# HGRN second pass: GpSimd multiplies the bf16 queries of the scores in place of VectorE

## The chip, the cores and the metric

One Trainium2 chip, eight cores, one program on all of them. Each core works on its own slice of the batch (one prompt sequence of 2048 tokens and 16 decode sequences of 8 tokens) and no core talks to another. The metric is the device time in microseconds of the slowest core. Before the change three runs gave 1015.0, 1015.06 and 1019.75 us, median 1015.06 us.

## The reference, cut to what matters

A layer projects the normed input, runs two recurrent mixers side by side (an mLSTM and an HGRN2), and projects their joined output. The change is in HGRN2, which for each of 8 heads (128 key channels, 128 value channels) computes chunk by chunk:

```python
logf = jnp.log(lbf + (1.0 - lbf) * jax.nn.sigmoid(fl))
kh = (1.0 - lbf) * jax.nn.sigmoid(-fl)
qs = jax.nn.silu(qh.astype(f32))
...
b = jnp.cumsum(fc, 2)
A = jnp.einsum('bhtk,bhsk,bhtsk->bhts', qc, kc, D)            # D = exp(b_t - b_s), causal
o = jnp.einsum('bhts,bhsv->bhtv', A, vc) + jnp.einsum('bhtk,bhkv->bhtv', qc * jnp.exp(b), S)
kd = kc * jnp.exp(b[:, :, -1:] - b)
S_new = jnp.exp(b[:, :, -1])[..., None] * S + jnp.einsum('bhsk,bhsv->bhkv', kd, vc)
```

The kernel writes `D` as a product: queries times `exp(b)` and keys times `exp(-b)`, both in bf16, so that the scores `A` are one matmul of the two. The queries times `exp(b)` times a decay of the tile, in f32, go against the state `S`.

## The kernel before, in words

The tokens of a core are worked off in two passes: pass 0 has 8 tiles of 128 prompt tokens, pass 1 has the other 8 and a ninth tile with the 128 decode tokens (16 sequences of 8). Each pass has three stages: HGRN, mLSTM, output projection. The change touches the HGRN stage of pass 1 alone, 486 to about 753 us of the profiled span.

In pass 1 a head's columns are cut into three units of 384 (tiles 0 to 2, 3 to 5, 6 to 8). The program text of each engine is written by hand as a loop over heads `h` and steps `s` 0 to 7, and that text is the order of its queue. Semaphores join the queues; a wait names an event of another engine's chain (`v_chain` for VectorE, `g_chain` for GpSimd and so on).

What a head's queries go through:

- ScalarE writes `A3` = exp of the summed log decays (f32, L1104), `Rt` = exp of the tile decays (L1111), and `QS` = silu of the projected queries (bf16, L1080).
- `qmod` on VectorE (L1677) writes `QM[h%2] = QS * A3` in bf16, 384 columns a call, three calls a head. TensorE's score matmuls (L767, L768, and L795 for the decode tile) read it; VectorE's copy into `QpH` (L1724) reads its last 128 columns.
- `decays` on GpSimd (L1973) writes `QMf[h%2] = A3 * Rt` in f32, four calls a head; `qmodf` on GpSimd (L1983) multiplies it with `QS`, in three calls of 384, 384 and 256 columns. TensorE reads it in the output matmuls (L787).
- `A3` and `QS` of the next head may be written only when both products have read them (waits in `logf` and `query` on ScalarE).

Other work on the same queues that the prediction speaks of: `kmod` on VectorE (`KM`, L1666); the masks `ATsb` (L1686), which TensorE waits for ahead of each output matmul (L782); the state update `SG` (L1695); `hs_add` on VectorE and `hs_decay` on GpSimd (`Sst`, L1737 and L2011), after which SyncE stores the decode state of a head (`sSo`) and loads the next (`sS`), which ScalarE casts into `Sb` (L1189) for TensorE (L805); `squares` and `normed` on GpSimd (`SQ` L1992, `On` L2003); and `load_w`, the weight loads, which GpSimd issues (`s_wr<-w_seq`, L1935), two blocks of 128 columns a call. TensorE's projections (L690) read `wr`.

At the start of an HGRN stage GpSimd's queue is: `decays` of head 0, `qmodf` of its units, then `load_w` 5 to 9. Load 5 brings the blocks of `z` of head 0 and `f` of head 1. TensorE works meanwhile on the value tokens (L736), and then needs the `z` block.

## Time and profile before

| | value |
|---|---|
| median of 3 runs | 1015.06 us |
| profiled execution, its time | 1013.06 us |
| its span, slowest core (core 4) | 1011.5 us |
| spans of the cores | 1002.3 to 1011.5 us |
| TensorE busy | 862.4 us (85%) |
| VectorE busy | 622.4 us (62%) |
| ScalarE busy | 512.4 us (51%) |
| GpSimd busy | 442.7 us (44%) |

Busy shares are averages over stages with different limits. The chain that ended last is followed back from the last instruction, at each step to what released it; what stands on it set the end. In a timeline a bracket such as `[1.67 <-ACT s_QS L1080]` is the idle time of the engine ahead of that row and what ended it. Times are from the start of the span of the core named, and of core 4 where none is named.

### The profile page before, as it was taken

To read this page: it belongs to the slowest core of one execution; us is meant where nothing else is said; L and a number is where in the kernel's file an instruction comes from. 1 tells how busy PE (TensorE), PEld (TensorE's weight loads), DVE (VectorE), ACT (ScalarE), POOL (GpSimd) and SP (SyncE) were. 2 spreads that over 40 slices of the span, in tenths; PEclk is the share of its full clock that TensorE was granted. 3 is DMA by queue.
4 is the path that set the end of the run, shared out by engine and by line. 5 is a ranking of instruction groups with operands and counts; after the bars stand their busy time and mean duration, and the time that the engine had idled before them with its cause. 6 is when DMAs were issued, how large, how long until landed. Compare 5 with 4: busy or idle time off the path is not lost.

```text
span 1011.5 us, 21921 instructions; the slowest of 8 cores (1002.3 to 1011.5 us)
## 1 busy us (share of the span) xinstructions
PE 862.4 (85%) x5312; PEld 478.3 (47%) x5358; DVE 622.4 (62%) x1422; ACT 512.4 (51%) x982; POOL 442.7 (44%) x636
## 2 busy tenths in 40 slices
PE   3789999998769788769998889989885699888996
PEld 2336554554445343335445556655543455554443
DVE  4325577776367565448525778777745378888435
ACT  3444456656256453136446666667634464554042
POOL 5032344444303544511033666676641357777500
PEclk9899899999989998999999999999998699998899
DMA  9384133222126652464335444445441755633844
GB/s 223 51 161 72 23 55 51 43 43 43 22 30 96 100 90 42 126 190 171 127 64 84 106 109 108 105 113 129 108 126 33 144 149 152 173 126 111 191 148 167
DMA packets 78803, 106.32 MB, mean 105 GB/s; under 512 B 4731, under 2 KB 63739, under 8 KB 78558
## 3 DMA queue, kind: packets, MB, share of 16 engines
q0 software_dynamic: 16960, 39.85, 25.0%
q1 hardware_dynamic: 61726, 65.08, 20.5%
q8 instruction: 53, 0.87, 0.4%
q14 instruction: 64, 0.52, 0.2%
HBM read 117.78 MB, written 26.98 MB: 143 GB/s over the span
## 4 chain that ended last, share of the span: by engine, by line
PE 57%; DVE 12%; issue 12%; ACT 7%; DMA 5%; POOL 5%; DVEq 1%; ACTq 0%; POOLq 0%; SPq 0%
PE bank L690 23%; PE bank L671 11%; PE bank L736 4%; PE bank L787 2%; DVE s_KM L1666 2%; DMA s_xtH<-x 2%; PE bank L473 1%; ACT s_Sb L1189 1%; PE bank L722 1%; POOL s_hn L2108 1%; PE bank L515 1%; POOL s_XA L2120 1%; PE bank L545 1%; DVE s_st L1479 1%; PE bank L586 1%
## 5 line engine op out<-in xcount | busy, mean ns | idle before, releaser
L690 PE MATMUL bank<-s_xnT,s_wr 128*128 128x384 bf16 (+1 forms) x1889 | 398.1, 359 | 29.9 <-ACT s_QS L1080 11.6
L690 PEld LDWEIGHTS bank<-s_xnT,s_wr 128*128 128x128 bf16 x1920 | 181.9, 100 | 184.8 <-issue 56.8
L1695 DVE SCALAR_TENSOR_TENSOR s_SG<-s_SG,s_Rt,bank 128x128 f32<-128x128 f32 x128 | 43.8, 342 | 103.3 <-PE bank L768 79.0
L1992 POOL TENSOR_TENSOR s_SQ<-s_Oh 128x384 bf16<-128x384 f32 (+1 forms) x40 | 39.5, 987 | 95.9 <-ACT s_Oh L1163 71.8
L1973 POOL TENSOR_TENSOR s_QMf<-s_A,s_Rt 128x256 f32<-128x256 f32 x64 | 38.8, 636 | 95.0 <-ACT s_Rt L1111 95.0
L2120 POOL TENSOR_TENSOR s_XA<-s_t1t,s_zb 128x384 bf16<-128x384 f32 (+1 forms) x40 | 39.6, 1009 | 69.0 <-DVE s_t1t L1524 69.0
L1935 POOL DMA_DIRECT2D s_wr<-w_seq x60 | 35.4, 590 | 67.1 <-PE bank L690 56.0
L1640 DVE TENSOR_TENSOR_SCAN s_AC<-s_msk,s_A 128x384 f32<-128x384 bf16 (+1 forms) x40 | 45.2, 1149 | 30.1 <-ACT s_A L1098 30.1
L1297 ACT ACTIVATE s_junk<-s_Y 128x512 bf16<-128x512 f32 x34 | 21.4, 630 | 75.4 <-POOLq L315 46.9
L736 PE MATMUL bank<-s_wr,s_xnT 128*128 128x512 bf16 x272 | 59.0, 379 | 0.0
L1666 DVE SCALAR_TENSOR_TENSOR s_KM<-s_A,s_AC 128x384 bf16<-128x384 f32 (+1 forms) x40 | 43.7, 1118 | 21.9 <-ACT s_AC L1118 21.9
L2003 POOL TENSOR_TENSOR s_On<-s_Oh,s_ssh 128x384 bf16<-128x384 f32 (+1 forms) x40 | 44.0, 1109 | 28.4 <-ACT s_ssh L1176 25.5
L1463 DVE SCALAR_TENSOR_TENSOR s_CF<-s_CF,s_DECb,bank 128x257 f32<-128x257 f32 x64 | 30.7, 479 | 40.9 <-PE bank L537 40.8
L787 PE MATMUL bank<-s_SG,s_QMf 128*128 128x128 f32 x240 | 54.2, 308 | 0.4
L2011 POOL TENSOR_TENSOR s_Sst<-s_Sst,s_P 128x256 f32<-128x256 f32 x64 | 49.9, 809 | 8.0 <-DVE s_Sst L1737 8.0
L1686 DVE TENSOR_TENSOR s_ATsb<-bank,s_cmask 128x128 bf16<-128x128 f32 x128 | 36.3, 283 | 24.1 <-PE bank L768 23.4
L1003 ACT ACTIVATE s_Cd<-s_CF,s_DECb 128x257 bf16<-128x257 f32 x60 | 30.9, 514 | 30.9 <-DVE s_CF L1463 28.9
L1983 POOL TENSOR_TENSOR s_QMf<-s_QS,s_QMf 128x512 f32<-128x512 bf16 (+2 forms) x40 | 45.2, 1148 | 0.6
L1014 ACT ACTIVATE s_numh<-bank 128x257 f32<-128x257 f32 x68 | 25.6, 383 | 37.1 <-PE bank L548 22.5
L2131 POOL TENSOR_TENSOR s_Cst<-s_Cst,s_DECb 128x256 f32<-128x256 f32 x64 | 39.9, 653 | 9.4 <-DMA s_Cst<-sC 9.4
L787 PEld LDWEIGHTS bank<-s_SG,s_QMf 128*128 128x128 f32 x240 | 36.9, 194 | 11.6 <-issue 1.4
L736 PEld LDWEIGHTS bank<-s_wr,s_xnT 128*128 128x128 bf16 x272 | 26.6, 98 | 32.0
(273 smaller groups left out, 1900.9 us busy)
## 6 DMA issues: line engine op xcount, KB each, us to landing
s_wr<-w_seq POOLq DMA_DIRECT2D x60, 512.0 KB, 6.9
s_Y<-x SPq DMA_DIRECT2D x17, 512.0 KB, 7.3
y<-s_Y SPq DMA_DIRECT2D x17, 512.0 KB, 2.7
s_Sst<-sS SPq DMA_DIRECT2D x16, 512.0 KB, 6.0
sSo<-s_Sst SPq DMA_DIRECT2D x16, 512.0 KB, 4.1
s_Cst<-sC SPq DMA_DIRECT2D x16, 512.0 KB, 4.4
sCo<-s_Cst SPq DMA_DIRECT2D x16, 512.0 KB, 3.0
s_xtO<-x SPq DMA_DIRECT2D x9, 512.0 KB, 4.7
```

What stands on the lines that cost most here:

```text
L671: m = e.matmul(banks[b][:, :], lhsT=src_[:, kc % 8, i * 128:(i + 1) * 128], rhs=wo[:, (kc + 8) % 16, :], start=kc == 0, stop=kc == 15)
L690: m = e.matmul(banks[b][:, 0:n], lhsT=wr[:, slot, k, :], rhs=xnT[:, k, c0:c0 + n], start=k == 0, stop=k == 7)
L736: m = e.matmul(banks[b][:, :], lhsT=xnT[:, k, i * 128:(i + 1) * 128], rhs=wr[:, s0_:s0_ + 4, k, :], start=k == 0, stop=k == 7)
L787: m = e.matmul(banks[bo][:, oc], lhsT=QMf[h % 2][:, cs], rhs=SG[:, h, :], start=False, stop=True)
L1640: e.tensor_tensor_scan(out=AC[:, c0:c0 + n], data0=msk64[:, c0:c0 + n], data1=A3[:, c0:c0 + n], initial=0.0, op0=ALU.mult, op1=ALU.add).th ...
L1666: e.scalar_tensor_tensor(out=KM[h % 2][:, c0:c0 + n], in0=A1[:, c0:c0 + n], scalar=1.0, in1=AC[:, c0:c0 + n], op0=ALU.add, op1=ALU.mult).t ...
L1695: e.scalar_tensor_tensor(out=SG[:, h, :], in0=SG[:, h, :], scalar=Rt[h % 2][:, i:i + 1], in1=banks[ringU.of("u", p, h, i)][:, 0:128], op0= ...
L1983: e.tensor_tensor(out=QMf[h % 2][:, c0:c0 + n], in0=QS[:, c0:c0 + n], in1=QMf[h % 2][:, c0:c0 + n], op=ALU.mult).then_inc(*g_chain.up(p, h ...
L2003: e.tensor_tensor(out=On[u % 2][:, 0:t1 - t0, :], in0=Oh[:, o:o + t1 - t0, :], in1=ssh[:, h % 2, t0:t1].unsqueeze(2).to_broadcast([128, t1 ...
L2011: m = e.tensor_tensor(out=Sst[hf][:, b0:b0 + 2, :], in0=Sst[hf][:, b0:b0 + 2, :], in1=P16[h % 2][:, 8 * hf + b0:8 * hf + b0 + 2].unsqueeze ...
L2120: m = e.tensor_tensor(out=XA[:, 2 * h + c, c0:c0 + n], in0=tv[:, c, :], in1=zv[:, c, :], op=ALU.mult)
L2131: m = e.tensor_tensor(out=Cst[gi % 3][:, b_, :], in0=Cst[gi % 3][:, b_, :], in1=DECb[:, h, 8 + 4 * g + b_:9 + 4 * g + b_].to_broadcast([12 ...
```

## The change

In pass 1 the product `QM = QS * A3` leaves VectorE's queue (24 instructions: three units of eight heads) and is put into GpSimd's, each one directly ahead of the `qmodf` of the same unit. Pass 0 is as it was. Every wait on `QM` of pass 1 now names GpSimd's chain. Operands, shapes and buffers are the same.

```diff
+        def qm_at(p, h, u):
+            return (g_chain if p == 1 else v_chain).at(p, h, "QM", u)
...
-                e.wait_ge(*v_chain.at(p, h, "QM", u))
+                e.wait_ge(*qm_at(p, h, u))
...
                     hs_add(h - 1, 0)
                     hs_add(h - 1, 1)
-                    qmod(1, h, 2)
...
                     squares(1, h, 0)
-                    if h < 7:
-                        qmod(1, h + 1, 0)
                     hs_q(h)
...
-                    if h < 7:
-                        qmod(1, h + 1, 1)
                     squares(1, h, 1)
...
                     kmod(p, 0, u)
-                    qmod(p, 0, u)
+                    if p == 0:
+                        qmod(p, 0, u)
...
+            def qmod(p, h, u):
+                c0, n, t0, t1 = units(p)[u]
+                e.wait_ge(*a_chain.at(p, h, "q", u))
+                e.wait_ge(*a_chain.at(p, h, "Ep"))
+                if h > 1:
+                    e.wait_ge(*(p_hs.at(h - 2, "at") if t1 == 9 else p_tile.at(p, h - 2, t1 - 1, "at")))
+                    if t1 == 9:
+                        e.wait_ge(*v_hs.at(h - 2, "Qp"))
+                e.tensor_tensor(out=QM[h % 2][:, c0:c0 + n], in0=QS[:, c0:c0 + n], in1=A3[:, c0:c0 + n], op=ALU.mult
+                                ).then_inc(*g_chain.up(p, h, "QM", u))
+
             def qmodf(p, h, u):
+                if p == 1:
+                    qmod(p, h, u)
```

The same replacement of the wait stands in `scores` on TensorE, `query` and `logf` on ScalarE and `hs_q` on VectorE.

GpSimd's queue at the start of the HGRN stage of pass 1, before and then after. `QMf0` is the f32 product of head 0, `QM0` the bf16 one, `wr` the weights.

```order
L2018 MEMSET s_QpH 128x2176
L1973 TENSOR_TENSOR s_QMf0<-s_A3,s_Rt0 128x256 x4
L1983 TENSOR_TENSOR s_QMf0<-s_QS,s_QMf0 128x384 x2
L1983 TENSOR_TENSOR s_QMf0<-s_QS,s_QMf0 128x256
L1935 DMA s_wr<-w_seq 128x2048 x6
```

After the change (lines are numbered anew, so L1995 is `qmodf` and L1985 the moved `qmod`):

```order
L1972 TENSOR_TENSOR s_QMf0<-s_A3,s_Rt0 128x256 x4
L1985 TENSOR_TENSOR s_QM0<-s_QS,s_A3 128x384
L1995 TENSOR_TENSOR s_QMf0<-s_QS,s_QMf0 128x384
L1985 TENSOR_TENSOR s_QM0<-s_QS,s_A3 128x384
L1995 TENSOR_TENSOR s_QMf0<-s_QS,s_QMf0 128x384
L1985 TENSOR_TENSOR s_QM0<-s_QS,s_A3 128x384
L1995 TENSOR_TENSOR s_QMf0<-s_QS,s_QMf0 128x256
L1934 DMA s_wr<-w_seq 128x2048 x6
```

Three products now stand ahead of the first weight load of the stage.

GpSimd's queue from the end of a head to the start of the next, here from head 6 to 7 (heads 0 to 5 are alike), before the change. `SQ` are the squares of the outputs, `Sst` the decode states.

```order
L1935 DMA s_wr<-w_seq 128x2048
L1983 TENSOR_TENSOR s_QMf1<-s_QS,s_QMf1 128x384
L1992 TENSOR_TENSOR s_SQ<-s_Oh 128x384
L1983 TENSOR_TENSOR s_QMf1<-s_QS,s_QMf1 128x384
L1983 TENSOR_TENSOR s_QMf1<-s_QS,s_QMf1 128x256
L1992 TENSOR_TENSOR s_SQ<-s_Oh 128x384
L2011 TENSOR_TENSOR s_Sst0<-s_Sst0,s_P160 128x256 x4
```

The same place after the change:

```order
L1934 DMA s_wr<-w_seq 128x2048
L1985 TENSOR_TENSOR s_QM1<-s_QS,s_A3 128x384
L1995 TENSOR_TENSOR s_QMf1<-s_QS,s_QMf1 128x384
L2004 TENSOR_TENSOR s_SQ<-s_Oh 128x384
L1985 TENSOR_TENSOR s_QM1<-s_QS,s_A3 128x384
L1995 TENSOR_TENSOR s_QMf1<-s_QS,s_QMf1 128x384
L1985 TENSOR_TENSOR s_QM1<-s_QS,s_A3 128x384
L1995 TENSOR_TENSOR s_QMf1<-s_QS,s_QMf1 128x256
L2004 TENSOR_TENSOR s_SQ<-s_Oh 128x384
```

One product has come in ahead of the middle squares and two behind them, ahead of the last squares and the decode state.

VectorE's queue at the start of head 7, before the change. `SG` is the state update and `ATsb` the masked scores of a tile.

```order
L1666 SCALAR_TENSOR_TENSOR s_KM1<-s_A1,s_AC 128x384
L1737 TENSOR_TENSOR s_Sst0<-s_Sst0,bank6 128x512
L1737 TENSOR_TENSOR s_Sst0<-s_Sst0,bank0 128x512
L1677 TENSOR_TENSOR s_QM1<-s_QS,s_A3 128x384
L1695 SCALAR_TENSOR_TENSOR s_SG<-s_SG,s_Rt1,bank3 128x128
L1686 TENSOR_TENSOR s_ATsb1<-bank3,s_cmask 128x128
```

The same place after the change:

```order
L1669 SCALAR_TENSOR_TENSOR s_KM1<-s_A1,s_AC 128x384
L1740 TENSOR_TENSOR s_Sst0<-s_Sst0,bank6 128x512
L1740 TENSOR_TENSOR s_Sst0<-s_Sst0,bank0 128x512
L1698 SCALAR_TENSOR_TENSOR s_SG<-s_SG,s_Rt1,bank3 128x128
L1689 TENSOR_TENSOR s_ATsb1<-bank3,s_cmask 128x128
```

The state update and the mask of tile 1 now follow the decode additions directly.

## Rows read from the trace of the kernel before

**Rows 1.** The page: shares of the chain that ended last, by engine.
```profile
PE 57%; DVE 12%; issue 12%; ACT 7%; DMA 5%; POOL 5%; DVEq 1%; ACTq 0%; POOLq 0%; SPq 0%
```

**Rows 2.** One head: start:end, length, busy PE, PEld, DVE, ACT, POOL, clock, DMA, GB/s.
```profile
559.30:587.30 28.00, 25.29 (x202) 16.43 (x202) 21.75 (x53) 18.62 (x36) 18.87 (x23) 1.00 0.50 116
...
671.80:699.90 28.10, 25.27 (x201) 16.51 (x201) 21.97 (x53) 18.68 (x36) 18.87 (x23) 1.00 0.52 116
```

**Rows 3.** Timeline, TensorE, head from 615.4: start, us, instruction, idle before.
```profile
625.93 0.22 PE L782 MATMUL bank<-s_vtok,s_ATsb 128*128 128x128 bf16 x1 [0.69 <-DVE s_ATsb L1686]
...
633.29 1.46 PE L690 MATMUL bank<-s_xnT,s_wr 128*128 128x384 bf16 x8 [1.67 <-ACT s_QS L1080]
```

**Rows 4.** Timeline, VectorE, the same head.
```profile
617.28 0.89 DVE L1677 TENSOR_TENSOR s_QM<-s_QS,s_A 128x384 bf16<-128x384 bf16 x1
618.81 0.35 DVE L1695 SCALAR_TENSOR_TENSOR s_SG<-s_SG,s_Rt,bank 128x128 f32<-128x128 f32 x1 [0.64 <-ACT s_A L1071]
```

**Rows 5.** Single lines, 486 to 760: count, duration ns min/median/max, starts.
```profile
L1677 DVE TENSOR_TENSOR s_QM<-s_QS,s_A x24: 545/618/1269, 515.4 to 730.4; 128x384 bf16<-128x384 bf16 x24
L1983 POOL TENSOR_TENSOR s_QMf<-s_QS,s_QMf x24: 915/1117/1235, 516.1 to 725.0; 128x384 f32<-128x384 bf16 x16, 128x256 f32<-128x256 bf16 x8
L1992 POOL TENSOR_TENSOR s_SQ<-s_Oh x24: 816/827/1239, 548.9 to 753.0; 128x384 bf16<-128x384 f32 x24
L1666 DVE SCALAR_TENSOR_TENSOR s_KM<-s_A,s_AC x24: 547/700/1269, 514.7 to 728.7; 128x384 bf16<-128x384 f32 x24
```

**Rows 6.** Timeline, GpSimd, end of that head and start of the next.
```profile
638.55 0.82 POOL L1992 TENSOR_TENSOR s_SQ<-s_Oh 128x384 bf16<-128x384 f32 x1 [1.62 <-ACT s_Oh L1163]
639.33 2.31 POOL L1983 TENSOR_TENSOR s_QMf<-s_QS,s_QMf 128x384 f32<-128x384 bf16 x2
645.18 0.83 POOL L1992 TENSOR_TENSOR s_SQ<-s_Oh 128x384 bf16<-128x384 f32 x1 [3.53 <-DVE s_Sst L1737]
```

**Rows 7.** Timeline, GpSimd, start of the stage of pass 1.
```profile
516.10 3.19 POOL L1983 TENSOR_TENSOR s_QMf<-s_QS,s_QMf 128x384 f32<-128x384 bf16 x3
519.24 1.70 POOL L1935 DMA_DIRECT2D s_wr<-w_seq  x3
```

**Rows 8.** Line L1935, window 519 to 519.6: the first of these loads alone.
```profile
DMA to landing us min/median/max: 6.5/6.5/6.5
```

**Rows 9.** Chain that ended last: start, us, what. Pass 1, then pass 0.
```profile
526.87 3.92 PE bank L690 x24
...
60.80 6.95 DMA s_wr<-w_seq
67.75 0.46 issue
68.21 1.69 PE bank L690 x7
```

**Rows 10.** Core 2 in pass 0: timeline of TensorE, and a 1 us stretch.
```profile
69.37 5.08 PE L690 MATMUL bank<-s_xnT,s_wr 128*128 128x512 bf16 x15 [2.27 <-DMA s_wr<-w_seq]
...
71.00:72.00 1.00, 1.00 (x4) 0.42 (x3) 0.00 (x0) 0.25 (x1) 0.00 (x0) 0.50 1.12 172
```

**Rows 11.** Timelines, start of head 7: VectorE, then TensorE, then ScalarE.
```profile
730.39 0.89 DVE L1677 TENSOR_TENSOR s_QM<-s_QS,s_A 128x384 bf16<-128x384 bf16 x1
731.20 0.34 DVE L1695 SCALAR_TENSOR_TENSOR s_SG<-s_SG,s_Rt,bank 128x128 f32<-128x128 f32 x1
...
731.88 0.27 PE L782 MATMUL bank<-s_vtok,s_ATsb 128*128 128x128 bf16 x1 [0.99 <-DVE s_ATsb L1686]
...
725.71 1.06 ACT L1189 ACTIVATE s_Sb<-s_Sst 128x1024 bf16<-128x1024 f32 x1 [0.40 <-DMA s_Sst<-sS]
```

**Rows 12.** Stretches of 1 us around it, columns as in rows 2.
```profile
731.00:732.00 1.00, 0.12 (x1) 0.10 (x1) 1.00 (x4) 0.00 (x0) 1.00 (x2) 0.71 0.26 74
732.00:733.00 1.00, 1.00 (x6) 0.70 (x5) 1.00 (x3) 0.67 (x1) 1.00 (x3) 0.50 0.00 0
...
738.00:739.00 1.00, 1.00 (x11) 0.74 (x9) 0.00 (x0) 0.17 (x1) 0.00 (x0) 0.88 0.95 209
```

More of the change, by code:

```diff
@@ L1078, in query @@
                     e.wait_ge(*g_chain.at(p, h - 1, "QMf", u))
-                    e.wait_ge(*v_chain.at(p, h - 1, "QM", u))
+                    e.wait_ge(*qm_at(p, h - 1, u))
                 e.activation(out=QS[:, c0:c0 + n], in_=banks[ringD.of("hq", p, h, u)][:, 0:n], func=AF.Silu).then_inc(*a_chain.up(p, h, "q", u))
@@ L1093, in logf @@
                 if h > 0:
-                    e.wait_ge(*v_chain.at(p, h - 1, "QM", u))
+                    e.wait_ge(*qm_at(p, h - 1, u))
                     e.wait_ge(*g_chain.at(p, h - 1, "QMf", u))
@@ L1722, in hs_q @@
                     e.wait_ge(*p_hs.at(h - 1, "o"))
-                e.wait_ge(*v_chain.at(1, h, "QM", 2))
+                e.wait_ge(*qm_at(1, h, 2))
                 e.tensor_copy(out=QpH[:].rearrange("p (b c) -> p b c", c=136)[:, :, 0:8],
```

## The prediction

> **What bounds the kernel now.** I read the chain of waits first, then a table of one-head stretches, then the timelines of TensorE, VectorE and GpSimd over one head, and last both ends of the stage. On the chain TensorE holds 57% of the span and VectorE 12% [rows 1]. The heads of the stage that the change touches take 28.0 and 28.1 us in the two rows shown (the first and the last of five heads, which fill 559.3 to 699.9, 28.1 us each), with TensorE busy about 25.3 us, VectorE 21.8 to 22.0 and GpSimd 18.9, all at the full clock of 2.4 GHz [rows 2]. So TensorE bounds a head, and VectorE can matter only where TensorE waits for it. In the head from 615.4 us the larger waits are 0.69 us for the mask of tile 3 and 1.67 us for ScalarE's queries [rows 3]. The mask stands behind two scans, the queries behind scans, centring and exponentials; no product `QM` is in either line, since VectorE stood idle between its last `QM` and them. The first thing to see is thus that the 24 products on VectorE are mostly not on the path.
>
> **What is removed.** A `QM` costs VectorE 0.545 us at its shortest, 0.618 in the median, 1.269 at most [rows 5]. In heads 1 to 6 the product of unit 2 ends at 618.17 and VectorE then idles 0.64 us before the state update at 618.81, which needs TensorE's matmuls of that tile [rows 4]: taking the product away lengthens an idle time. The other two stand in steps 6 and 7, where VectorE runs ahead of TensorE too. I cost these at nothing; the cover is TensorE's projections. If that cover were gone, 2 us a head would come back as gain.
>
> The one `QM` on the path is that of head 7. There are no `f`, `q`, `z` projections left to cover VectorE. The product starts at 730.39, the state update follows at 731.20, then the mask, and TensorE starts the output matmul at 731.88 after 0.99 us idle [rows 11]. Without the product update and mask come 731.20 - 730.39 = 0.81 us earlier, and TensorE has idle time for all of it. Gain 0.81 us; what is late next is the mask itself (0.2 us of idle stays). Bounds: nothing, if the state update is held by another wait, and 0.99 us, the whole hole.
>
> **What is added, in the heads.** Three products of 128 x 384 on GpSimd, bf16 times f32 to bf16. The trace has none of that form; the nearest are `QMf` (bf16 times f32 to f32), 0.915 us at its shortest and 1.235 at most, and `SQ` (f32 to bf16), 0.816 to 1.239 [rows 5]. I take 0.92 us, the row with the same inputs, and keep 0.82 and 1.24 as ends. The first new product fits into the 1.62 us that GpSimd idles before the middle squares. The other two follow: its last `QMf` of a head ends at 639.33 + 2.31 = 641.64, so the queue ends at 643.5 (at 1.24 us each: 644.1), and the next squares start at 645.18 after 3.53 us of idle, which leaves 1.1 to 1.7 us [rows 6]. The first scores of the next head need only unit 0, done before the middle squares of 638.55, and run when that head begins. Queued behind the new products stand the last squares, then the decay of the decode state, which starts the store and load of the next state; none of it moves. Cost: nothing, seven times.
>
> **What is added, at the start of the stage.** Here the order costs. GpSimd's three `QMf` of head 0 run 516.10 to 519.29 and the first weight load goes out at 519.24 [rows 7]; it lands 6.5 us later, at 525.74 [rows 8]. It carries the `z` block, and TensorE starts on it at 526.87 [rows 9]. In pass 0 the same load was late, and that chain shows the latency behind a landing: 67.75 to 68.21, 0.46 us [rows 9]. So the slack today is 526.87 - 525.74 - 0.46 = 0.67 us. Three products at 0.92 us put the load back 2.76 us, so TensorE stalls 2.76 - 0.67 = 2.1 us. With 0.82 us a product, and 0.4 us given back since VectorE's products no longer run beside GpSimd's, the delay is 2.1 and the stall 1.4; with 1.24 it is 3.7 and 3.0. Nothing returns it: all of head 0 waits for TensorE. Loads 6 and 7 are late by the same, but their blocks come up only in later steps of head 0. The other cores finish before or with core 4 (1002.3 to 1011.5 us), so its slack sets the sum. VectorE's queue gets shorter there, but it only waits for TensorE afterwards.
>
> Against the price of 0.92 us stands a rule of the Trainium skill (GPSIMD Engine Reference, § 4.1 Engine selection): elementwise work with two inputs belongs on VectorE, being about 2x slower on GpSimd. The trace has 0.915 against 0.545, 1.7x. At 2x a product would be an estimated 1.09 us, the delay 3.3 and the stall 2.6 us, and the sum 0.5 us higher than mine.
>
> GpSimd and VectorE also slow each other: `KM`, with two inputs in SBUF, takes 0.547 us at best and 1.269 at most [rows 5]. The skill (SBUF — State Buffer, § Who interferes with whom) has it that a VectorE instruction with two SBUF inputs and a GpSimd instruction that reads SBUF shut each other out completely. By that rule the two `KM` and the diagonal left beside the six products would add up to an estimated 3 x 0.55 us to GpSimd's queue, and my sum would rise by about 1.1 us. Against full exclusion speaks 516.10 to 519.29 itself: GpSimd's three products (at least 2.5 us alone) and three of VectorE's (1.65 us alone) fitted into 3.19 us [rows 7]. I keep the smaller price.
>
> **Sum.** +2.1 - 0.8 = +1.3 us. The profiled execution took 1013.06 us (span 1011.5), so it would take 1014.4. It lay 2.0 us under the median of the runs, 1015.06; on that the forecast is 1016.4 us.
>
> **The rivals.**
>
> *The clock falls at the new stall.* On core 2 in pass 0 a stall of 2.27 us at this very place was followed by half clock (1.2 GHz): 15 matmuls took 5.08 us and the stretch 71 to 72 was granted 0.50 [rows 10]; on core 4 seven took 1.69 us [rows 9]. That is 5.08 - 15 x 0.24 = 1.5 us. For: a stall of 2.1 us is close to it. Against: core 4 waited for its late load there too (the `issue` piece ends at 68.21) and kept its clock. Time: 1016.4 + 1.5 = 1017.9.
>
> *The clock stays up at head 7.* Now it falls at 731.4 and is back at 738.1 [rows 12], so 6.7 us run at half speed and 3.4 would be saved. The hole of 0.99 us just before is nearly gone in the changed kernel. Against: TensorE waits often around there anyway, ahead of the hole too. Time: 1016.4 - 3.4 = 1013.0.
>
> *The load stays hidden.* It could land quicker than 6.5 us. Against: in pass 0 it took 6.95 [rows 9]. Time: 1015.06 - 0.8 = 1014.3.
>
> *Slower: GpSimd becomes late at each head's end.* Its two products behind the middle squares have 645.18 - 641.64 = 3.5 us, so this decides from 1.77 us a product. Beyond it, the decay of the decode state, its store and its load come late, and ScalarE's cast for TensorE with them; in head 7 that load is already waited for 0.40 us [rows 11]. At 2.3 us a product (1.269 - 0.545 = 0.7 us of blocking on top, twice, on 0.92) the excess is 2 x 0.53 = 1.1 us over seven heads, 7.4 us: 1016.4 + 7.4 = 1023.8. Against: no row of this form is over 1.24 us.
>
> **How the numbers follow.** Forecast 0.60, clock fall at the stall 0.12, clock kept 0.12, load hidden 0.08, GpSimd late 0.08. 0.5% of 1015 us is 5.1 us, about what a measurement of this kernel can tell from no change. The first four lie inside it. Faster by over 0.5% needs kept clock and hidden load together with something more; I give that 0.06. Slower gets the last rival's 0.08 and 0.03 for a clock fall with a product at the dear end. That leaves 0.83 for no change. The range is 1012.0, below the kept clock, to 1019.5: clock fall (1017.9) with the dear end of the stall (+0.9) and some scatter. The forecast's own range is 1015 to 1018.
>
> **What would show it.** VectorE about 15 us less busy (24 times 0.618) and GpSimd 22 us more (24 times 0.92); the heads still 28.1 us; the first weight load of pass 1 near 3 us later after the start of the value tokens and TensorE waiting 1.4 to 3.0 us for it ahead of the `z` projection; TensorE's wait at tile 1 of head 7 down from 0.99 to about 0.2 us; no new wait for `QM` in the scores. I am wrong if a head becomes longer or shorter by over 0.3 us, or if the load shows no wait.

## The result and the profile after

The changed kernel took 1020.32 us in the median of 20 executions, the kernel before, run beside it on the same chip, 1013.38 us. The ratio of the comparable executions is 1.0051, with a 95% interval of 1.0029 to 1.0072: about 5 us slower (a few executions were disturbed, the highest took 1078.02 us, and the comparison leaves them out). On another chip the same pair gave 1.0023 [1.0010, 1.0037], 2.3 us slower. The forecast was 1.3 us slower, 1016.4 us. On its base of 1015.06 us the first ratio gives 1020.2 us, 0.7 us above the top of the stated range (1019.5) and at the edge of the 0.5% that was called no change; the second gives 1017.4 us, inside both. The profiled execution took 1017.73 us. Lines below 370 stand three lines lower than before (L690 is now L693, L782 is L785); GpSimd's new product is L1985, its old one L1995, its squares L2004, its state update L2023, the weight load L1934.

First the page of the profile: busy times by engine, then the chain that ended last by engine (compare [rows 1]).

```profile
PE 865.1 (85%) x5312; PEld 480.1 (47%) x5358; DVE 611.1 (60%) x1398; ACT 512.5 (50%) x982; POOL 459.2 (45%) x660
...
PE 54%; issue 13%; DVE 12%; ACT 8%; DMA 7%; POOL 5%; DVEq 1%; ACTq 0%; POOLq 0%; SPq 0%
```

The spans of four of the cores:

```profile
core 0: 1003.2 us, clock 0.949
core 1: 1011.9 us, clock 0.943
core 2: 1015.9 us, clock 0.944
...
core 4: 1004.7 us, clock 0.945
```

VectorE has 24 instructions fewer and 11.3 us less work (622.4 before), GpSimd 24 more and 16.5 us more (442.7 before). On the chain DMA has risen from 5% to 7%. And in both kernels the eight cores form two groups: four end near 1003 us and four near 1011. The later four are already later at the first value token of pass 1 (about 498 against 490 us), and the kernel's time is that of the last core. What a late core pays counts; what an early one pays doesn't.

**The start of the stage.** GpSimd on core 2, start, duration, instruction:

```profile
516.41 1.23 POOL L1985 TENSOR_TENSOR s_QM<-s_QS,s_A 128x384 bf16<-128x384 bf16 x1
517.61 1.23 POOL L1995 TENSOR_TENSOR s_QMf<-s_QS,s_QMf 128x384 f32<-128x384 bf16 x1
...
521.00 0.91 POOL L1985 TENSOR_TENSOR s_QM<-s_QS,s_A 128x384 bf16<-128x384 bf16 x1
521.87 0.68 POOL L1995 TENSOR_TENSOR s_QMf<-s_QS,s_QMf 128x256 f32<-128x256 bf16 x1
522.48 1.70 POOL L1934 DMA_DIRECT2D s_wr<-w_seq  x3
```

From the first product to the load it is 522.48 - 516.41 = 6.07 us; before, it was 519.24 - 516.10 = 3.14 us [rows 7]. Counted from the first product the load goes out 2.93 us later. Against TensorE's last value-token matmul, whose end it leads by 4.88 us on every core and led by 7.63 us before, it is 2.75 us later. What TensorE then shows, timelines of core 2 and of core 0:

```profile
529.55 5.74 PE L693 MATMUL bank<-s_xnT,s_wr 128*128 128x384 bf16 x24 [2.19 <-DMA s_wr<-w_seq]
...
521.88 4.06 PE L693 MATMUL bank<-s_xnT,s_wr 128*128 128x384 bf16 x24 [0.62 <-DMA s_wr<-w_seq]
```

And the landing of that one load, line L1934 in a window that holds it alone, core 2 and core 0 (before, core 4: 6.5 [rows 8]):

```profile
DMA to landing us min/median/max: 6.8/6.8/6.8
...
DMA to landing us min/median/max: 5.3/5.3/5.3
```

The 24 matmuls of `z` wait 2.19 us on the late core and 0.62 us on the early one, because the same transfer takes 6.8 us there and 5.3 us here. On core 2 they also take 5.74 us in place of 4.06: part of them ran at half clock, and that is another 1.68 us.

**Head 0.** TensorE on core 2, the eight matmuls after the wait for ScalarE's queries, in the kernel after and then before:

```profile
554.17 2.51 PE L693 MATMUL bank<-s_xnT,s_wr 128*128 128x384 bf16 x8 [1.67 <-ACT s_QS L1083]
```
```profile
552.96 1.46 PE L690 MATMUL bank<-s_xnT,s_wr 128*128 128x384 bf16 x8 [1.67 <-ACT s_QS L1080]
```

One-microsecond stretches around it, after and then before (columns as in [rows 2], the clock is third from the end):

```profile
553.00:554.00 1.00, 0.00 (x0) 0.00 (x0) 1.00 (x2) 0.99 (x3) 1.00 (x2) 1.00 0.00 0
554.00:555.00 1.00, 0.83 (x4) 0.50 (x5) 0.05 (x1) 0.87 (x3) 0.74 (x1) 0.71 0.00 0
555.00:556.00 1.00, 1.00 (x5) 0.48 (x4) 0.00 (x0) 0.00 (x0) 0.00 (x0) 0.50 0.00 0
```
```profile
553.00:554.00 1.00, 1.00 (x7) 0.61 (x8) 0.00 (x0) 0.67 (x2) 0.54 (x1) 1.00 0.00 0
```

The wait is the same 1.67 us in both kernels. Before, the clock stayed at 2.4 GHz; after, it fell to 1.2 GHz for some 3.4 us. So head 0 takes 29.6 us on six cores instead of 27.65, and core 7 has the fall one head later. On the two cores without the fall in head 0 it takes 27.9 us, 0.3 us more than before.

**Heads 1 to 5.** The matmul `hs_scores` issues once a head, so its starts give the heads' length; I call the start a head's marker. Core 2 after (L798), heads 1 and 6, and before (L795), the same:

```profile
580.86 0.22 PE L798 MATMUL bank<-s_QM,s_KM 128*128 128x128 bf16 x1
...
720.25 0.22 PE L798 MATMUL bank<-s_QM,s_KM 128*128 128x128 bf16 x1
```
```profile
577.92 0.22 PE L795 MATMUL bank<-s_QM,s_KM 128*128 128x128 bf16 x1
...
718.70 0.22 PE L795 MATMUL bank<-s_QM,s_KM 128*128 128x128 bf16 x1
```

139.39 us against 140.78 us over five heads: 27.88 against 28.16, each head 0.28 us shorter (0.25 in the mean over all cores). The waits of TensorE over three of these heads name the place; after, then before:

```profile
PE bank L693 <- ACT s_QS L1083: 5.0, 3, 1.7
PE bank L785 <- DVE s_ATsb L1689: 1.2, 3, 0.4
```
```profile
PE bank L690 <- ACT s_QS L1080: 5.0, 3, 1.7
PE bank L782 <- DVE s_ATsb L1686: 1.8, 3, 0.6
```

It is the mask of tile 3 (0.69 us in [rows 3]). How it got shorter is seen in the stretch ahead of it, core 1: GpSimd's state update, VectorE's diagonal `dg`, VectorE's scans and the mask's matmul; after, then before:

```profile
651.05 2.77 POOL L2023 TENSOR_TENSOR s_Sst<-s_Sst,s_P 128x256 f32<-128x256 f32 x4
...
652.62 0.74 DVE L1620 TENSOR_TENSOR s_dg<-s_identb,s_cwcol 128x512 bf16<-128x512 bf16 x1
...
656.20 2.24 DVE L1643 TENSOR_TENSOR_SCAN s_AC<-s_msk,s_A 128x384 f32<-128x384 bf16 x2 [0.67 <-ACT s_A L1101]
...
659.02 0.22 PE L785 MATMUL bank<-s_vtok,s_ATsb 128*128 128x128 bf16 x1 [0.38 <-DVE s_ATsb L1689]
```
```profile
641.88 3.09 POOL L2011 TENSOR_TENSOR s_Sst<-s_Sst,s_P 128x256 f32<-128x256 f32 x4
...
643.50 1.00 DVE L1617 TENSOR_TENSOR s_dg<-s_identb,s_cwcol 128x512 bf16<-128x512 bf16 x1
...
647.09 2.43 DVE L1640 TENSOR_TENSOR_SCAN s_AC<-s_msk,s_A 128x384 f32<-128x384 bf16 x2 [0.47 <-ACT s_A L1098]
...
650.10 0.22 PE L782 MATMUL bank<-s_vtok,s_ATsb 128*128 128x128 bf16 x1 [0.57 <-DVE s_ATsb L1686]
```

GpSimd's first group of updates takes 0.32 us less, and VectorE's diagonal beside its last update 0.26 us less. Behind the diagonal stand VectorE's decode additions, and behind these GpSimd's second group of updates: counted from the state update ahead of the diagonal (652.15 and 643.04) it starts 3.07 us later in place of 3.26. The two scans run beside that second group. They start 4.05 us later in both kernels and take 0.19 us less, and the wait for the mask is 0.57 - 0.38 = 0.19 us shorter, the very amount of the scans.

**Head 7**, core 4, as in [rows 11] and [rows 12]. VectorE, TensorE, and the clock:

```profile
724.12 0.34 DVE L1698 SCALAR_TENSOR_TENSOR s_SG<-s_SG,s_Rt,bank 128x128 f32<-128x128 f32 x1
...
724.81 0.22 PE L785 MATMUL bank<-s_vtok,s_ATsb 128*128 128x128 bf16 x1 [0.19 <-DVE s_ATsb L1689]
```
```profile
724.00:725.00 1.00, 0.81 (x5) 0.28 (x3) 0.90 (x4) 0.55 (x2) 1.00 (x2) 1.00 0.19 53
725.00:726.00 1.00, 0.78 (x7) 0.50 (x7) 1.00 (x3) 0.54 (x1) 1.00 (x3) 1.00 0.08 21
```

The hole of 0.99 us is 0.19 us, and the clock stays up. From head 6's marker to head 7's six cores take 24.3 us; before, seven took 26.1 to 26.6 and core 4 28.2. Cores 1 and 7 kept a fall there and took 25.5.

**The sum.** I measured three parts on every core: from the last value-token matmul to the first scores ("start"), from head 0's marker to head 7's ("heads"), and from there to the first matmul after the gate sums, which open the mLSTM stage ("end"). Means over eight cores of one profiled execution, good to about 0.05 us:

| | start | heads | end | sum against before |
|---|---|---|---|---|
| before | 5.41 | 194.99 | 44.16 | |
| after | 7.09 | 193.40 | 45.20 | +1.1 |
| after, second chip | 7.62 | 193.49 | 44.73 | +1.3 |

The start costs 1.7 to 2.2 us, the heads give 1.6 back although head 0 lost 1.9 on most cores, and the end gives some of that away again, by falls of the clock in the gate sums. On core 2, which set the time, the parts are +4.0 (start), -1.7 (heads) and +3.1 us (end), in all +5.4, against the means of before. Its span grew by 5.2 us; the time ahead of the stage (-3.0) and behind it (+2.9) differs too, and cancels.

### The profile page after: what moved, and what is told of

It reads as the page before. It is cut to its first block, busy times and chain, and to the rows that moved or that the text cites. A ratio compares the mean times of both kernels' runs of the same rounds, so it can differ in the third digit from the quotient of the medians.

```text
span 1015.9 us, 21921 instructions; the slowest of 8 cores (1000.1 to 1015.9 us)
## 1 busy us (share of the span) xinstructions
PE 865.1 (85%) x5312; PEld 480.1 (47%) x5358; DVE 611.1 (60%) x1398; ACT 512.5 (50%) x982; POOL 459.2 (45%) x660
## 4 chain that ended last, share of the span: by engine, by line
PE 54%; issue 13%; DVE 12%; ACT 8%; DMA 7%; POOL 5%; DVEq 1%; ACTq 0%; POOLq 0%; SPq 0%
PE bank L693 23%; PE bank L674 10%; PE bank L739 4%; PE bank L790 2%; DVE s_KM L1669 2%; DMA s_xtH<-x 2%; PE bank L476 2%; DMA s_Cst<-sC 1%; ACT s_Sb L1192 1%; DMA s_wr<-w_seq 1%; POOL s_hn L2120 1%; PE bank L725 1%; PE bank L518 1%; PE bank L808 1%; PE bank L548 1%
## 5 line engine op out<-in xcount | busy, mean ns | idle before, releaser
L693 PE MATMUL bank<-s_xnT,s_wr 128*128 128x384 bf16 (+1 forms) x1889 | 398.6, 359 | 35.4 <-ACT s_QS L1083 11.7
L693 PEld LDWEIGHTS bank<-s_xnT,s_wr 128*128 128x128 bf16 x1920 | 181.8, 100 | 190.5 <-issue 62.9
L2004 POOL TENSOR_TENSOR s_SQ<-s_Oh 128x384 bf16<-128x384 f32 (+1 forms) x40 | 39.0, 976 | 79.5 <-ACT s_Oh L1166 62.6
L1934 POOL DMA_DIRECT2D s_wr<-w_seq x60 | 35.4, 591 | 69.8 <-PE bank L693 61.5
L2015 POOL TENSOR_TENSOR s_On<-s_Oh,s_ssh 128x384 bf16<-128x384 f32 (+1 forms) x40 | 44.0, 1109 | 27.6 <-ACT s_ssh L1179 25.5
L1689 DVE TENSOR_TENSOR s_ATsb<-bank,s_cmask 128x128 bf16<-128x128 f32 x128 | 36.3, 283 | 29.9 <-PE bank L771 29.5
L2023 POOL TENSOR_TENSOR s_Sst<-s_Sst,s_P 128x256 f32<-128x256 f32 x64 | 47.7, 776 | 8.7 <-DVE s_Sst L1740 8.7
L1995 POOL TENSOR_TENSOR s_QMf<-s_QS,s_QMf 128x512 f32<-128x512 bf16 (+2 forms) x40 | 43.1, 1087 | 0.3
L1017 ACT ACTIVATE s_numh<-bank 128x257 f32<-128x257 f32 x68 | 25.5, 382 | 35.0 <-PE bank L551 25.5
L739 PEld LDWEIGHTS bank<-s_wr,s_xnT 128*128 128x128 bf16 x272 | 26.6, 98 | 32.0
```

The costliest lines, as they stand in the source:

```text
L693: m = e.matmul(banks[b][:, 0:n], lhsT=wr[:, slot, k, :], rhs=xnT[:, k, c0:c0 + n], start=k == 0, stop=k == 7)
L739: m = e.matmul(banks[b][:, :], lhsT=xnT[:, k, i * 128:(i + 1) * 128], rhs=wr[:, s0_:s0_ + 4, k, :], start=k == 0, stop=k == 7)
L1995: e.tensor_tensor(out=QMf[h % 2][:, c0:c0 + n], in0=QS[:, c0:c0 + n], in1=QMf[h % 2][:, c0:c0 + n], op=ALU.mult).then_inc(*g_chain.up(p, h ...
L2015: e.tensor_tensor(out=On[u % 2][:, 0:t1 - t0, :], in0=Oh[:, o:o + t1 - t0, :], in1=ssh[:, h % 2, t0:t1].unsqueeze(2).to_broadcast([128, t1 ...
L2023: m = e.tensor_tensor(out=Sst[hf][:, b0:b0 + 2, :], in0=Sst[hf][:, b0:b0 + 2, :], in1=P16[h % 2][:, 8 * hf + b0:8 * hf + b0 + 2].unsqueeze ...
```

## Experiments

Each was timed against the kernel before on the same chip. They came in four groups, each with its own runs of the kernel before: experiments 1, 2, 3 and 5; 4, 6, 7 and 8; 11 and 12; 9 and 10. The theory: the loss is all at the start of the stage (late load, late cores, and half clock behind the stall), the gain all in heads 1 to 7. The rivals: the products as such slow GpSimd and VectorE or the scores, or the difference is chance.

**1. The changed kernel once more.** No edit.

> The changed kernel once more, beside the three others of this call. Measured before: 0.5% slower than the kernel before (ratio 1.0051). Theory A (the late first weight load of the stage costs, the heads gain): the stall ahead of the z projection is 0.6 to 2.4 us on every core, larger on the cores that are late anyway, heads 1 to 6 are 27.9 us instead of 28.1, and the ratio lies between 1.002 and 1.007. Theory B (GpSimd is late in the heads): at least one head is longer than 28.1 us.

1.0023 [1.0010, 1.0037]. The `z` matmuls on the late cores 0 and 7 and on the early core 1, timelines of TensorE:

```profile
531.52 5.74 PE L693 MATMUL bank<-s_xnT,s_wr 128*128 128x384 bf16 x24 [2.50 <-DMA s_wr<-w_seq]
...
529.47 4.06 PE L693 MATMUL bank<-s_xnT,s_wr 128*128 128x384 bf16 x24 [1.93 <-DMA s_wr<-w_seq]
...
522.60 4.06 PE L693 MATMUL bank<-s_xnT,s_wr 128*128 128x384 bf16 x24 [0.47 <-DMA s_wr<-w_seq]
```

The late cores wait 1.93 to 2.61 us and three of four then take 5.74 us; the early ones wait 0.47 to 0.51 and keep their clock. From last value token to first scores it is 9.2 us on late cores and 6.1 on early ones, against 5.4 before. Head 0 takes 29.6 us on five cores, heads 1 to 5 27.9 us. The loss is no chance; the two intervals, [1.0029, 1.0072] and this one, share 1.0029 to 1.0037.

**2. Loads first, in the changed kernel.**

```diff
-                decays(p, 0)
+                if p == 1:
+                    load_w(p, 5)
+                decays(p, 0)
+                if p == 1:
+                    load_w(p, 6)
+                    load_w(p, 7)
                 for u in range(nu):
                     qmodf(p, 0, u)
-                for j in range(5, 10):
+                for j in range(8 if p == 1 else 5, 10):
                     load_w(p, j)
```

> The changed kernel with weight load 5 issued ahead of the decays and loads 6 and 7 ahead of the six products of head 0 in pass 1. Theory A: no core waits for a weight load ahead of the z projection, the fall of the clock in head 0 is gone with the stall, and what is left is the gain of the heads (0.25 us each) and of head 7 (0.8 to 2.1 us): 2 to 4 us faster than the kernel before, ratio 0.996 to 0.998. Theory B (the loss sits in the heads or at the end of the stage): still 2 to 5 us slower than before, ratio 1.002 to 1.005.

0.9987 [0.9976, 0.9998]. No wait for the load on any core, start 5.41 us, head 0 27.9 us. The loss of 2.3 us is gone and 1.3 us of gain stands in its place: the order of GpSimd's queue at this one place carried all of it (of the change of 3.6 us, 1.5 is what early loads give by themselves, experiment 3). A fall of the clock came up in head 1 on four cores (29.6 us), so it is not bound to head 0.

**3. Loads first, in the kernel before.** The same edit.

> The kernel before with the same earlier order of loads 5 to 7 in pass 1, products on VectorE as they were. Theory A: the load was never waited for here, so nothing changes: within 1 us, ratio 0.999 to 1.001, and run e1 is faster than this one by 2 to 4 us. Rival (an earlier load is worth something by itself): ratio under 0.998.

0.9985 [0.9974, 0.9996]. I had seen no wait to remove there, and the profile shows no part that changed (start 5.42, heads 194.81 us). The gain is small but its interval ends below 1, so the expected ratio of 0.999 to 1.001 was missed. So experiment 2 can't be read as the moved products' gain: the changed kernel with early loads is no faster than the kernel before with early loads.

**4. Loads first in both passes.** As experiment 2, with the condition true for pass 0 too.

> As e1, and the same earlier order of loads 5 to 7 in pass 0, where TensorE waited 1.8 to 2.3 us for load 5 on the late cores. Theory A: e1's gain and another 1 to 2.5 us: 3 to 6 us faster than before, ratio 0.994 to 0.997. Rival (the lateness of a core is made up elsewhere): the same as e1.

0.9980 [0.9963, 0.9996]. TensorE's wait for the load in pass 0 (2.27 us on core 2 [rows 10]) is gone on every core, and yet the time is that of experiment 2 within the intervals, and the cores are as late at the start of pass 1 as ever (489.7 to 498.1 us). The further gain of 1 to 2.5 us did not come; the rival had it right. Against experiment 2 the start of pass 0 is 1.0 us shorter in the mean over the cores, but its last value-token matmul comes 0.8 us later and the stretch from its gate sums to pass 1 takes 0.5 us longer. Whether the edit did that or scatter between two executions is not shown.

**5 to 8. Splitting the products.** One function decides which engine takes a product of pass 1 (`g_chain` or `v_chain`), and VectorE's calls stand where they stood before:

```diff
+        def on_pool(p, h, u):
+            return p == 1 and h > 0              # 5: head 0 stays on VectorE
+            return p == 1 and h == 0             # 6: head 0 alone moves
+            return p == 1 and h > 0 and u == 2   # 7: unit 2 of heads 1 to 7 moves
+            return p == 1 and h > 0 and u < 2    # 8: units 0 and 1 of heads 1 to 7 move
```

> The changed kernel with the three products of head 0 back on VectorE, those of heads 1 to 7 on GpSimd. Theory A: nothing stands ahead of the loads, no stall at the z projection, heads 27.9 us, head 7 shorter: 2 to 4 us faster than before, like e1. Theory B: still slower than before, ratio over 1.002, since 21 of the 24 products are on GpSimd.

0.9980 [0.9969, 0.9991]: faster than the kernel before. Start 5.42 us, heads 192.24 us, no fall of the clock in heads 0 to 5, 24.3 to 24.5 us from head 6's marker to head 7's on seven cores.

> Only the three products of head 0 of pass 1 on GpSimd, the other 21 on VectorE. Theory A: the stall at the z projection and a fall of the clock in head 0 are there, heads 28.1 us and head 7 as before, so this is the dearest of all: 3 to 7 us slower than before, ratio 1.003 to 1.007. Theory B (loss in the heads): ratio 1.000 to 1.001.

1.0042 [1.0027, 1.0057]: the loss alone. Start 7.10 us, head 0 29.5 us on six cores, heads 1 to 5 28.05 us (28.14 before). The two halves add up: -0.20% and +0.42% against +0.23% for the whole change, each within about 0.15%.

> Only the products of unit 2 of heads 1 to 7 on GpSimd (seven). If the gain of the heads comes from the product that stood between the decode additions and the diagonal on VectorE, beside GpSimd's decay of the decode state: heads 27.9 us, the wait of TensorE at tile 1 of head 7 down from 0.99 to about 0.2 us, 2 to 4 us faster than before, ratio 0.996 to 0.998. If any product taken off VectorE helps alike: a third of it, about 28.05 us a head.

0.9993 [0.9977, 1.0009]. By the time no gain is shown, and 0.996 to 0.998 was expected. The trace shows one: from head 0's marker to head 6's it is 167.5 us on every core, 168.4 us before and 167.35 us in the changed kernel on the one core without a fall there. So unit 2 alone gives 0.85 of 1.0 us over six heads, though not the same in each: single heads take 27.5 to 28.2 us. In the traces its product on VectorE lies right ahead of GpSimd's updates of the state, and with it gone these take 2.77 us and the scans 2.24 us, as in the full change.

> Only the products of units 0 and 1 of heads 1 to 7 on GpSimd (fourteen). Theory A: they were covered on VectorE and are covered on GpSimd: heads 28.1 us, head 7 keeps its 0.99 us hole and its fall of the clock, within 1 us of before, ratio 0.999 to 1.001. If any product taken off VectorE helps alike: about 27.95 us a head and 1 to 2 us faster.

1.0025 [1.0009, 1.0041], a loss that I hadn't expected. From head 0's marker to head 6's it is 168.4 us, as before, so the products of units 0 and 1 give nothing. The loss comes behind head 6's marker: TensorE on core 1, and the clock there.

```profile
714.26 2.21 PE L696 MATMUL bank<-s_xnT,s_wr 128*128 128x384 bf16 x7 [1.67 <-ACT s_QS L1086]
```
```profile
713.00:714.00 1.00, 0.00 (x0) 0.00 (x0) 1.00 (x3) 0.99 (x2) 1.00 (x2) 1.00 1.15 344
714.00:715.00 1.00, 0.74 (x4) 0.39 (x5) 0.93 (x1) 0.97 (x3) 1.00 (x2) 0.75 0.31 91
715.00:716.00 1.00, 1.00 (x5) 0.50 (x4) 0.00 (x0) 0.00 (x0) 1.00 (x2) 0.50 0.00 1
```

It is the same wait of 1.67 us for the queries that every head has, and this time, on six cores of eight, the clock fell behind it; so from head 6's marker to head 7's they take 27.2 to 28.9 us, where seven cores of the kernel before take 26.1 to 26.6. Of the two others core 0 takes 27.0 us, and core 6, whose next stretch at half clock is twice as long (6.8 us), 28.0 us.

**9. Three more products on GpSimd, and VectorE keeps its own.**

```diff
                 e.wait_ge(*g_chain.at(p, h, "EpR"))
+                if p == 1 and h == 0:
+                    e.wait_ge(*p_tile.at(0, 7, 7, "at"))
+                    e.tensor_tensor(out=QM[1][:, c0:c0 + 384], in0=QS[:, c0:c0 + 384], in1=A3[:, c0:c0 + 384], op=ALU.mult)
                 e.tensor_tensor(out=QMf[h % 2][:, c0:c0 + n], in0=QS[:, c0:c0 + n], ...
```

VectorE's product of head 1 waits for them, since it writes the same buffer later.

> The kernel before, and on GpSimd three more products of 128 x 384 (bf16 queries times f32 decays to bf16) at the start of pass 1, ahead of each of its own; they go into a buffer that is overwritten later, and VectorE keeps all of its own products. Nothing moves from one engine to the other, only GpSimd's queue and with it the loads of pass 1 come later by about 2.8 us. Theory (the late load is the whole loss at the start, with the clock falls behind it): as the kernel with only head 0's products moved, ratio 1.004 (1.002 to 1.006), last value-token matmul to first scores 7 us or more on the late cores, head 0 at 29.5 us on most cores. Rival (the loss at head 0 comes from the scores waiting for products that GpSimd makes late): ratio under 1.002, and head 0 at 27.65 us.

1.0026 [1.0001, 1.0051]. GpSimd and TensorE on core 1, timelines:

```profile
515.80 0.99 POOL L1987 TENSOR_TENSOR s_QM<-s_QS,s_A 128x384 bf16<-128x384 bf16 x1 [0.20 <-POOL s_QMf L1975]
...
522.58 1.70 POOL L1937 DMA_DIRECT2D s_wr<-w_seq  x3
...
529.56 5.74 PE L690 MATMUL bank<-s_xnT,s_wr 128*128 128x384 bf16 x24 [3.06 <-DMA s_wr<-w_seq]
```

Lateness of the load alone, with nothing moved between engines, brings back the wait (3.06 us, 3.28 on core 3), the half clock behind it (5.74 us) and a loss of the right size. Start 8.56 us in the mean. But head 0 takes 27.65 us here on every core: I had expected its fall of the clock too, and it didn't come. That fall needs more than the late load.

**10. The same, loads first.** Experiment 9 with the edit of experiment 2.

> As the run with three more products on GpSimd, and the load of the z block goes out ahead of the decays, the next two ahead of the products. GpSimd is late in its own work as there, the load is not. Theory (the load alone costs): no wait of TensorE for the load, 5.4 us from the last value token to the first scores, and the ratio of the kernel before with early loads, 0.9985 (0.997 to 1.000). Rival (GpSimd's lateness itself or its blocking of VectorE costs at the start): head 0 longer than 27.7 us on most cores and a ratio of 1.001 to 1.004.

0.9984 [0.9959, 1.0009]. TensorE on core 1 has no wait ahead of `z`:

```profile
528.49 4.06 PE L690 MATMUL bank<-s_xnT,s_wr 128*128 128x384 bf16 x24
```

Start 5.40, heads 194.85 us, the ratio of experiment 3 (0.9985). GpSimd has the same work and the same order of products as in experiment 9, and no loss is left.

**11. Head 0 on VectorE and loads first.** Experiments 5 and 2 together, to see if the gains add.

> Heads 1 to 7 take their products on GpSimd, head 0 of pass 1 keeps them on VectorE, and in pass 1 the load of the z block goes out ahead of the decays, the next two ahead of the products. Theory (the two gains are of different places: shorter heads from the moved products, -0.20%, and the early loads, -0.15% on the kernel before): they add, ratio 0.9965 (0.995 to 0.998). Rival (both act through the same few clock falls): as either alone, 0.998 to 0.999, because a fall that is gone can't be saved twice.

0.9992 [0.9965, 1.0019]. All eight cores now have the same 192.1 us of heads, 2.9 us less than before, and a start of 5.41 us; the end took 1.3 us more (45.48). That the gains add is not shown: the interval holds both answers, and nothing here beats experiment 5.

**12. Units 0 and 1 on GpSimd and loads first.**

> Heads 1 to 7 take the products of units 0 and 1 on GpSimd and that of unit 2 on VectorE, as in the run that lost 0.25%, and the loads of pass 1 go out early as in the runs with early loads. Theory (the loss was a fall of the clock in head 6, which sits where the idle times of that head happen to lie and moves with the start of the stage): the loss goes or moves to another head, ratio 0.998 to 1.001. Rival (this split makes each head slower in itself, by a wait that the moved products of units 0 and 1 make): ratio stays 1.001 to 1.003, and the head with the fall is head 6 again on most cores.

1.0012 [0.9984, 1.0040]. Undecided by the time. In the trace six cores have the fall in head 6 again and take 27.2 or 28.9 us to head 7's marker; cores 3 and 5 don't have it and take 26.5. The heads, 196.10 us, are those of experiment 8. The rival had expected the fall in head 6 again; but the start is 5.4 us in both, so this did not test whether the start moves it.

The parts and the measured difference, side by side (us; the last column is the ratio times 1015):

| experiment | start | heads | end | sum against before | measured |
|---|---|---|---|---|---|
| the change, first chip | 7.09 | 193.40 | 45.20 | +1.1 | +5.2 |
| 1 changed again | 7.62 | 193.49 | 44.73 | +1.3 | +2.3 |
| 2 loads first | 5.41 | 193.18 | 44.87 | -1.1 | -1.3 |
| 3 before, loads first | 5.42 | 194.81 | 44.42 | +0.1 | -1.5 |
| 4 loads first in both passes | 5.42 | 192.57 | 45.55 | -1.0 | -2.0 |
| 5 head 0 on VectorE | 5.42 | 192.24 | 44.65 | -2.2 | -2.0 |
| 6 head 0 alone moved | 7.10 | 195.67 | 44.40 | +2.6 | +4.3 |
| 7 unit 2 of heads 1 to 7 | 5.42 | 192.12 | 45.07 | -2.0 | -0.7 |
| 8 units 0 and 1 | 5.4 | 196.10 | 44.55 | +1.5 | +2.5 |
| 9 three more products | 8.56 | 194.96 | 44.01 | +3.0 | +2.6 |
| 10 the same, loads first | 5.40 | 194.85 | 44.25 | -0.1 | -1.6 |
| 11 head 0 on VectorE, loads first | 5.41 | 192.06 | 45.48 | -1.6 | -0.8 |
| 12 units 0 and 1, loads first | 5.4 | 196.10 | 44.67 | +1.6 | +1.2 |

The three parts tell the losses from the rest, but they don't order the gains: experiments 3 and 10 have no part that changed and gained 1.5 and 1.6 us, experiments 7 and 11 have 2.0 and 1.6 us in the parts and gained 0.7 and 0.8. The sum is of one execution and the last column of many. The means understate the change itself and experiment 6, where the late cores pay more than the mean.

## Why the prediction was right or wrong

**The direction and the place were right, the size was not.** The forecast was a small loss from one new stall at the start of the stage, less one gain at head 7. Experiments 6, 9 and 10 show the loss, experiment 5 the gain. But on the first chip the loss was four times the forecast.

**"The delay is 2.76 us."** Measured 2.93 from the first product on, and 2.75 against TensorE's last value token. A product costs 0.92 us when VectorE leaves GpSimd alone; line L1985 over the stage on core 4:

```profile
L1985 POOL TENSOR_TENSOR s_QM<-s_QS,s_A x24: 910/922/1359, 508.7 to 720.3; 128x384 bf16<-128x384 bf16 x24
```

That is 0.922 against VectorE's 0.545 at best, 1.7 times. The Trainium skill's factor of about 2 (GPSIMD Engine Reference, § 4.1 Engine selection) would have given an estimated 1.09 us. The two engines do slow each other, but not by their whole durations. In experiment 9 the six products took 522.58 - 515.80 = 6.78 us with two of VectorE's products beside them, and 6.07 us without them in the changed kernel. VectorE in experiment 9, core 1:

```profile
517.13 1.26 DVE L1679 TENSOR_TENSOR s_QM<-s_QS,s_A 128x384 bf16<-128x384 bf16 x1
518.32 1.27 DVE L1666 SCALAR_TENSOR_TENSOR s_KM<-s_A,s_AC 128x384 bf16<-128x384 f32 x1
```

Each engine starts an instruction every 1.19 us there. One strictly after the other they would need 0.545 + 0.915 = 1.46 us. The full exclusion of the Trainium skill (SBUF — State Buffer, § Who interferes with whom), taken over whole durations as the prediction did, would have cost GpSimd an estimated 2 x 0.545 = 1.09 us for the two products. They cost it 6.78 - 6.07 = 0.71 us. Keeping the smaller price was right.

**"The stall is 2.1 us, 1.4 to 3.0; core 4's slack sets the sum."** The wait was 1.48 to 2.61 us on late cores and 0.47 to 0.76 on early ones. The size was right for the cores that count. The reason given was half of it: I took one landing time (6.5 us) for all. In the kernel before it is 5.2 to 5.5 us on early cores and 5.7 to 6.5 on late ones, and with the load put back 6.1 to 7.2 on late ones. And from landing to TensorE's start it is 529.55 - 529.31 = 0.24 us (core 2), where the sum had pass 0's 0.46.

**The failed step: the clock.** I had "the clock falls at the new stall, +1.5" at 0.12 as a case of its own and nothing of it in the sum. It happened on the slowest core of the profiled execution and on three of four late cores in the repeat, at 1.68 us. And no case had the second fall, in head 0: +1.9 us on most cores, behind a wait of 1.67 us that had been there all along. Stall 2.2, fall 1.7 and fall 1.9 are 5.8 us on core 2 where the sum had 2.1. Pass 0 had given one core for the fall and one against it; of the eleven waits of 2.19 us or more at this place in pass 1 that the traces hold, eight were followed by half clock. A late core has one of the falls, both or none (in the repeat, core 0 both, cores 2 and 4 the first, core 7 none), which is why a mean over cores says little.

**"The heads still take 28.1 us."** 27.87 us for heads 1 to 5. The step "I cost these at nothing; the cover is TensorE's projections" looked only at the product's own place in VectorE's queue. Idle time did follow it [rows 4], but beside it ran GpSimd, and what GpSimd got rid of there reached VectorE's scans some 6 us later and with them the mask of tile 3. Experiments 7 and 8 put this on unit 2. Over five heads it is 1.25 us that the sum lacked; head 0 without a fall is 0.3 us longer, so 1.0 us over six. The sign set for being wrong was a head longer or shorter by over 0.3 us. Heads 1 to 5 just stayed inside it; head 0, longer by 1.9 us on six cores, did not, so by its own sign the prediction was wrong there.

**"Head 7: 0.81 us, 0.2 us of idle stays."** Right as to the hole, 0.99 to 0.19 us. But the clock stayed up as well on six cores (the rival at 0.12), so the stretch to head 7's marker got 2.1 us shorter. The rival's price of 3.4 us was read on core 4, the one core whose stretch was 28.2 us long before.

**"VectorE 15 us less busy, GpSimd 22 us more."** 11.3 and 16.5. The copies of `QpH` now read beside GpSimd; groups of heads 1 to 5 on core 2, after and then before (count, busy, mean ns):

```profile
L1727 DVE COPY s_QpH<-s_QM 128x128 bf16<-128x128 bf16 x5 | 3.9, 784 | 0.0
...
L1995 POOL TENSOR_TENSOR s_QMf<-s_QS,s_QMf 128x256 f32<-128x256 bf16 x5 | 3.4, 671 | 0.0
```
```profile
L1983 POOL TENSOR_TENSOR s_QMf<-s_QS,s_QMf 128x256 f32<-128x256 bf16 x5 | 5.6, 1123 | 0.0
...
L1724 DVE COPY s_QpH<-s_QM 128x128 bf16<-128x128 bf16 x5 | 0.9, 187 | 0.0
```

A copy grew fourfold, and GpSimd's own last product shrank by 0.45 us. Neither is on TensorE's path.

**"GpSimd late at each head's end"** (0.08) did not come: on core 1 its last product of a head ended at 648.32 and it then idled 1.95 us before the squares.

In all: the steps that were in the sum gave +1.3 and hold within 0.2 us; those left out are up to two new falls of the clock (1.7 and 1.9 us), one that on most cores no longer happens (2.1 - 0.8 = 1.3 us back), and the shorter heads (1.25 us back). With one fall that makes +0.7 us (head 0's 0.3 us is in the 1.9), with both +2.4. That this is near the second chip's +2.3 is in part luck: its slowest core, which had both falls, shows +4.3 at the start, -0.7 in the heads and +0.5 at the end. The first comparison's +5 needs the 3.1 us that core 2 lost at the end of the stage as well; that such losses belong to the change is not shown.

**Open.** Why early loads gain 0.15% in a kernel that shows no wait for them (experiment 3; experiment 10 has the same ratio, but its interval includes 1). Whether the shorter heads are worth anything in time once the loads are early (experiments 2, 4 and 11 are no faster than experiment 3 beyond the intervals). What the removed stall of pass 0 turned into (experiment 4). What makes the clock fall behind one wait of 1.67 us and not behind the same wait a head earlier: experiments 2, 8 and 9 moved the fall to head 1, to head 6 and away, and I can't say from these what each had in common. An edit that inserts only an idle time in TensorE was not tried.

## What to carry to other kernels

Before work is added to an engine, look at what that engine issues behind it: three products of 0.92 us cost nothing where GpSimd idled, and over 2 us where a weight load stood queued behind them. Put the load first, or keep the work out of the one place where it has no slack; here head 0 on VectorE and the rest on GpSimd gives 0.9980 [0.9969, 0.9991] where moving all gives 1.0023 on the same chip. And price a stall on the cores that finish last, with half clock behind it as a likely part of it rather than as a remote case.

## What the hardware showed

- In the changed kernel, on both chips, the same 512 KB load took 5.1 to 5.4 us on the cores that reach the stage first and 6.1 to 7.2 us on those that issue it some 4 to 11 us later. So TensorE waited 0.5 to 0.8 us on the first and 1.5 to 2.6 us on the last.
- After a stall of 2.2 us or more ahead of `z` in pass 1, the 24 matmuls took 5.74 us (half clock for part of them) on core 2, on cores 0, 2 and 4 of the repeat, on core 7 of experiment 6 and on cores 1, 3 and 4 of experiment 9; but after 2.33 us on core 1 of the first profile, 2.32 us on core 0 of experiment 6 and 3.04 us on core 6 of experiment 9 they took 4.06 us. Eight times of eleven; after the shorter waits at this place, 1.94 us and less, never.
- A wait of 1.67 us in each head is harmless in the kernel before and is followed by half clock in head 0 (the changed kernel, experiment 6), head 1 (experiments 2 and 4) or head 6 (8 and 12). A gain or loss of 1.7 to 1.9 us can come from a change that touches nothing near it.
- Taking one product off VectorE made GpSimd's neighbouring group quicker (3.09 to 2.77 us), and by way of it VectorE's diagonal (1.00 to 0.74 us) and, six microseconds later, its scans (2.43 to 2.24 us).
